# The two dense products around the experts: another order in w_out, and the first three w_pg tiles as plain fp32 products with four accumulators

### What does this kernel compute?

```python
c = jax.nn.silu(layernorm(c, conf_ln_g[l], conf_ln_b[l]))          # 1024 conformer channels
r_out = hs * jax.nn.gelu(l_gate)                                    # 1024 recurrent channels
h = h + jnp.concatenate([c, r_out], axis=-1) @ w_out[l]             # 2048 x 2048
h = h + hier_moe(rmsnorm(h, norm2_g[l]), w_grp[l], b_grp[l], w_rt[l], b_rt[l],
                 w_gate[l], w_up[l], w_down[l])                     # 32 experts, 400 MB of weights
gate = jax.nn.sigmoid(rmsnorm(h, ple_norm_g[l]) @ w_pg[l] + b_pg[l])  # 2048 x 2048
h = h + gate * (p[l] @ w_ple[l])
...
return rmsnorm(h, final_g), ...
```

### What was edited?

In `w_out`, the first three tiles first take the products of the seven blocks in `MIX_FIRST` (recurrent blocks 8 to 14), in three accumulators, and then, tile by tile, the nine blocks in `MIX_REST`. In `w_pg`, the first three tiles are plain fp32 products of the weights as they were loaded and of an unsplit copy `gx` of the scaled activations; the split of activations into `gx_hi` and `gx_lo` moves behind the squares, and the split products start with tile 3. The gate's accumulators rotate over four banks, the split of weights runs four tiles ahead instead of three, and VectorE makes a tile's remainder after the gate's last two steps instead of before them.

```diff
--- before.py
+++ after.py
@@ -37,7 +37,12 @@
 CH_EXP = 12
 NCH = E * CH_EXP
 PG_SLOTS = 4
-MIX_ORDER = list(range(TC, KD - 1)) + list(range(TC)) + [KD - 1]
+PG_PLAIN = 3
+GATE_BANK = (0, 1, 2, 6)
+BACK = {4: (0,), 5: (1, 2), **{m: (m - 3,) for m in range(6, KD)}}
+MIX_FIRST = list(range(TC, KD - 1))
+MIX_REST = list(range(TC)) + [KD - 1]
+MIX_ORDER = MIX_FIRST + MIX_REST
 GATE_ORDER = [k for u in range(KD // 2) for k in (u, u + KD // 2)]
 
 
@@ -411,6 +417,14 @@
 
     def hi_slot(t):
         return t % PG_SLOTS if t < KD else PG_HI[t % PG_SLOTS]
+
+    def split_count(t):
+
+        return t + 1 if t < KD else t + 1 - PG_PLAIN
+
+    def gx(i):
+
+        return ring[:, Y_SLOTS[i // 7], i % 7 * TOK:(i % 7 + 1) * TOK]
 
     def tile_view(t):
         v = a["w_out" if t < KD else "w_pg"].rearrange("l (k p) c -> p (l k) c", p=P)
@@ -747,23 +761,8 @@
             if 26 <= n < 30:
                 var(n - 26)
 
-        def high_high(t, n, ks, ready):
-            for i, k in enumerate(ks):
-                if ready:
-                    pe.wait_ge(ready, i + 1)
-                pe.matmul(ps[:, n % 3, 0:TOK], ring_r[:, hi_slot(t), k, :], gate_hi(t)[:, k, :], start=(i == 0), stop=False)
-
-        def low_high(t, n, ks):
-            for k in ks:
-                pe.matmul(ps[:, n % 3, 0:TOK], ring_r[:, lo_slot(t), k, :], gate_hi(t)[:, k, :], start=False, stop=False)
-
-        def high_low(t, n, ks, ready):
-            for i, k in enumerate(ks):
-                if ready:
-                    pe.wait_ge(ready, i + 1)
-                mm = pe.matmul(ps[:, n % 3, 0:TOK], ring_r[:, hi_slot(t), k, :], gate_lo(t)[:, k, :], start=False,
-                               stop=(i == KD - 1))
-            mm.then_inc(acc_full, 1)
+        def acc_bank(n):
+            return n % 3 if n < CT_PG else GATE_BANK[(n - CT_PG) % 4]
 
         def gate_hi(t):
             return x_hi if t < KD else gx_hi
@@ -773,8 +772,8 @@
 
         def split_product(t, n, ks, ready):
 
-            out = ps[:, n % 3, 0:TOK]
-            pe.wait_ge(w_lo_ready, t + 1)
+            out = ps[:, acc_bank(n), 0:TOK]
+            pe.wait_ge(w_lo_ready, split_count(t))
             for i, k in enumerate(ks):
                 if ready:
                     pe.wait_ge(ready, i + 1)
@@ -784,6 +783,34 @@
                 mm = pe.matmul(out, w_lo, gate_hi(t)[:, k, :], start=False, stop=(i == KD - 1))
             mm.then_inc(acc_full, 1)
 
+        def first_high(t, n):
+
+            pe.wait_ge(w_hi_ready, t + 1)
+            for i, k in enumerate(MIX_FIRST):
+                if t == 0:
+                    pe.wait_ge(mix_hi_ready, i + 1)
+                pe.matmul(ps[:, acc_bank(n), 0:TOK], ring_r[:, hi_slot(t), k, :], x_hi[:, k, :], start=(i == 0), stop=False)
+            pe.wait_ge(w_lo_ready, split_count(t))
+            for k in MIX_FIRST:
+                pe.matmul(ps[:, acc_bank(n), 0:TOK], ring_r[:, lo_slot(t), k, :], x_hi[:, k, :], start=False, stop=False)
+
+        def first_low(t, n):
+            for i, k in enumerate(MIX_FIRST):
+                if t == 0:
+                    pe.wait_ge(mix_lo_ready, i + 1)
+                pe.matmul(ps[:, acc_bank(n), 0:TOK], ring_r[:, hi_slot(t), k, :], mix_lo[:, k, :], start=False, stop=False)
+
+        def rest_product(t, n):
+            out = ps[:, acc_bank(n), 0:TOK]
+            for i, k in enumerate(MIX_REST):
+                if t == 0:
+                    pe.wait_ge(mix_lo_ready, len(MIX_FIRST) + i + 1)
+                w_hi, w_lo = ring_r[:, hi_slot(t), k, :], ring_r[:, lo_slot(t), k, :]
+                pe.matmul(out, w_hi, x_hi[:, k, :], start=False, stop=False)
+                pe.matmul(out, w_hi, mix_lo[:, k, :], start=False, stop=False)
+                mm = pe.matmul(out, w_lo, x_hi[:, k, :], start=False, stop=(i == len(MIX_REST) - 1))
+            mm.then_inc(acc_full, 1)
+
         def turn_rows(m):
 
             pe.wait_ge(h_added, m + 1)
@@ -813,13 +840,21 @@
                 last = turn(ps[0:r, 5 + j // 4, (j % 4) * P:(j % 4 + 1) * P], src, r)
             last.then_inc(tail_turned, 1)
 
+        for m in range(2):
+            pe.wait_ge(acc_free, CT_OUT + m - 3 + 1)
+            first_high(m, CT_OUT + m)
+        for m in range(2):
+            first_low(m, CT_OUT + m)
+        pe.wait_ge(acc_free, CT_OUT)
+        first_high(2, CT_OUT + 2)
+        first_low(2, CT_OUT + 2)
         for m in range(KD):
             n = CT_OUT + m
             if m < 3:
-                pe.wait_ge(acc_free, n - 3 + 1)
+                rest_product(m, n)
             else:
                 pe.wait_ge(h_added, m - 3 + 1)
-            split_product(m, n, MIX_ORDER, mix_lo_ready if m == 0 else None)
+                split_product(m, n, MIX_ORDER, None)
             if m >= 1:
                 logits(m - 1)
                 turn_rows(m - 1)
@@ -1028,27 +1063,24 @@
                 last = turn(ps[0:r, 3 + m % 2, c * P:(c + 1) * P], hT[:, m, c * P:c * P + r], r)
             last.then_inc(h3_turned, 1)
 
-        pe.wait_ge(w_hi_ready, KD + 1)
-        high_high(KD, CT_PG, GATE_ORDER, gx_hi_ready)
-        pe.wait_ge(w_lo_ready, KD + 1)
-        low_high(KD, CT_PG, GATE_ORDER)
-        pe.wait_ge(w_hi_ready, KD + 2)
-        high_high(KD + 1, CT_PG + 1, GATE_ORDER, None)
-        pe.wait_ge(w_lo_ready, KD + 2)
-        low_high(KD + 1, CT_PG + 1, GATE_ORDER)
-        high_low(KD, CT_PG, GATE_ORDER, gx_lo_ready)
-        high_low(KD + 1, CT_PG + 1, GATE_ORDER, None)
+        for m in range(PG_PLAIN):
+            pe.wait_ge(*landed("tile", KD + m))
+            for i, k in enumerate(GATE_ORDER):
+                if m == 0:
+                    pe.wait_ge(gx_ready, i + 1)
+                mm = pe.matmul(ps[:, GATE_BANK[m], 0:TOK], ring[:, lo_slot(KD + m), k * P:(k + 1) * P], gx(i),
+                               start=(i == 0), stop=(i == KD - 1))
+            mm.then_inc(acc_full, 1)
         pe.wait_ge(sq3_summed, KD)
         pe.matmul(ps[:, 7, 0:TOK], ones[:, :], acc3[:, :], start=True, stop=True).then_inc(sum3_full, 1)
-        for m in range(2, KD):
-            if m >= 3:
-                pe.wait_ge(z3_ready, m - 3 + 1)
-            split_product(KD + m, CT_PG + m, GATE_ORDER, None)
-            if m >= 3:
-                turn_back(m - 3)
-        turn_back(KD - 3)
-        turn_back(KD - 2)
-        turn_back(KD - 1)
+        for m in range(PG_PLAIN, KD):
+            if m >= 4:
+                pe.wait_ge(z3_ready, m - 4 + 1)
+            split_product(KD + m, CT_PG + m, GATE_ORDER, gx_lo_ready if m == PG_PLAIN else None)
+            for b in BACK.get(m, ()):
+                turn_back(b)
+        for m in range(KD - 3, KD):
+            turn_back(m)
         pe.wait_ge(sq4_summed, KD)
         for c in range(3):
             r = ROWS[c]
@@ -1240,19 +1272,19 @@
                 take_y(i, extra)
         act.wait_ge(extra_done, 1)
 
-        round_weights(KD)
         for i, k in enumerate(GATE_ORDER):
             act.wait_ge(main["added"], UNITS * (E - 1) + i // 2 + 1)
-            act.activation(gx_hi[:, k, :], hT[:, k, :], ACT.Copy, scale=vT[:, V_PN + k:V_PN + k + 1])\
-                .then_inc(gx_hi_ready, 1)
-            if i == 3:
-                round_weights(KD + 1)
+            act.activation(gx(i), hT[:, k, :], ACT.Copy, scale=vT[:, V_PN + k:V_PN + k + 1]).then_inc(gx_ready, 1)
         act.dma_start(ring[:, FING_SLOT, :], a["final_g"].partition_broadcast(P)).then_inc(fing_loaded, 16)
-        round_weights(KD + 2)
         for i, k in enumerate(GATE_ORDER):
             if i >= 2:
                 act.wait_ge(sq3_summed, i - 1)
             act.activation(sqt[:, i % 2, :], hT[:, k, :], ACT.Square).then_inc(sq3_ready, 1)
+            if i == 7:
+                round_weights(KD + PG_PLAIN)
+        for i, k in enumerate(GATE_ORDER):
+            act.wait_ge(gx_ready, i + 1)
+            act.activation(gx_hi[:, k, :], gx(i), ACT.Copy).then_inc(gx_hi_ready, 1)
         act.wait_ge(ms_ready, 3)
         act.activation(rbt[:, :], rbt[:, :], ACT.Sqrt).then_inc(root_ready, 1)
 
@@ -1268,8 +1300,8 @@
             act.wait_ge(z3_ready, m + 1)
             act.activation(zt[:, m % 2, :], zt[:, m % 2, :], ACT.Sigmoid, bias=vT[:, V_BPG + m:V_BPG + m + 1])\
                 .then_inc(sig_ready, 1)
-            if m + 3 < KD:
-                round_weights(KD + m + 3)
+            if m + 4 < KD:
+                round_weights(KD + m + 4)
             if m:
                 square4(m - 1)
         square4(KD - 1)
@@ -1431,7 +1463,7 @@
 
         def rest_weights(t):
 
-            dve.wait_ge(w_hi_ready, t + 1)
+            dve.wait_ge(w_hi_ready, split_count(t))
             lo = ring_r[:, lo_slot(t), :, :].rearrange("p k c -> p (k c)")
             hi = ring_r[:, hi_slot(t), :, :].rearrange("p k c -> p (k c)")
             dve.tensor_tensor(lo, ring[:, lo_slot(t), :], hi.bitcast(F32), ALU.subtract).then_inc(w_lo_ready, 1)
@@ -1474,7 +1506,8 @@
             dve.wait_ge(mix_hi_ready, i + 1)
```

(22 more changed lines are left out.)

### What did one profiled run look like?

The page is one execution under the profiler, slowest core; times in us unless marked ns, Lnnn a source line. Parts: engine busy times, 40 slices in busy tenths (PEclk is TensorE's granted clock), DMA queues, the critical chain, the costliest instruction groups (busy, mean ns, idle before and its releaser), DMA issues.

```text
span 1544.8 us, 18186 instructions
## 1 busy us (share of the span) xinstructions
PE 1426.0 (92%) x7555; PEld 814.2 (53%) x7555; DVE 633.8 (41%) x1233; ACT 238.8 (15%) x387; POOL 128.2 (8%) x113
## 2 busy tenths in 40 slices
PE   6999998999999999989999989999999899988996
PEld 4888887788865333333333333333333333335895
DVE  4698743654463323223222322322232232227565
ACT  4100155533310000000000000000000000005433
POOL 2000000133100000000000000000000000003232
PEclk9999999999999999999999999999999999999998
DMA  9935340254559999999999999999999999995551
GB/s 286 276 139 207 117 110 1 62 142 136 220 206 384 421 421 421 422 420 421 421 421 421 421 421 420 421 421 421 421 422 420 420 422 420 421 417 165 150 162 57
DMA packets 149853, 482.67 MB, mean 312 GB/s; under 512 B 8313, under 2 KB 90785, under 8 KB 99682
## 3 DMA queue, kind: packets, MB, share of 16 engines
q1 hardware_dynamic: 148426, 475.46, 78.8%
q0 software_dynamic: 912, 2.89, 0.7%
q10 hardware_dynamic: 432, 3.15, 0.5%
HBM read 479.06 MB, written 3.42 MB: 312 GB/s over the span
## 4 chain that ended last, share of the span: by engine, by line
PE 46%; DMA 43%; DVE 5%; ACT 4%; issue 1%; POOL 1%; DVEq 0%; ACTq 0%; SPq 0%; POOLq 0%
DMA ring<-in_w_up_dram 42%; PE ps L654 15%; PE ps L948 13%; PE ps L970 3%; PE ps L782 2%; PE ps L784 2%; PE ps L783 2%; ACT ring_r L1118 2%; DVE ring_r L1437 2%; PE ps L912 1%; POOL acc L554 1%; PE ps L630 1%; DVE zt L1731 1%; PE ps L668 1%; PE ps L803 1%
## 5 line engine op out<-in xcount | busy, mean ns | idle before, releaser
L948 PE MATMUL ps<-ring,xwin 128*64 128x512 f32 x1984 | 456.2, 600 | 62.9 <-DMA ring<-in_w_up_dram 62.8
L1665 DVE TENSOR_TENSOR hT<-hT,ps 128x528 f32<-128x528 f32 x256 | 171.5, 701 | 380.2 <-PE ps L912 378.9
L948 PEld LDWEIGHTS ps<-ring,xwin 128*64 128x64 f32 x1984 | 152.9, 137 | 320.2 <-issue 320.2
L654 PE MATMUL ps<-xT,ring 128*128 128x264 f32 x1024 | 233.1, 390 | 0.0
L970 PE MATMUL ps<-ring,hid 128*64 128x512 f32 x1024 | 228.5, 599 | 0.0
L654 PEld LDWEIGHTS ps<-xT,ring 128*128 128x128 f32 x1024 | 196.4, 192 | 34.1
L912 PE MATMUL ps<-sel,ysb 64*128 64x264 f32 x1024 | 162.7, 418 | 1.5 <-DVE ysb L1657 0.8
L912 PEld LDWEIGHTS ps<-sel,ysb 64*128 64x128 f32 x1024 | 87.2, 185 | 114.1 <-issue 100.8
L970 PEld LDWEIGHTS ps<-ring,hid 128*64 128x64 f32 x1024 | 71.0, 137 | 140.3 <-issue 129.6
L1213 ACT ACTIVATE sgl<-ps 64x512 f32<-64x512 f32 x32 | 18.8, 588 | 571.8 <-PE ps L948 571.8
L598 POOL COPY xwin<-xTs 128x1024 f32 x31 | 32.4, 1046 | 844.3 <-PE ps L948 824.5
(11 more groups left out here) (323 smaller groups left out, 1220.0 us busy)
## 6 DMA issues: line engine op xcount, KB each, us to landing
ring<-in_w_gate_dram SPq DMA_DIRECT2D x128, 1024.0 KB, 26.4
ring<-in_w_up_dram SPq DMA_DIRECT2D x128, 1024.0 KB, 26.0
ring<-in_w_down_dram SPq DMA_DIRECT2D x128, 1024.0 KB, 26.4
ring<-in_w_in_dram SPq DMA_DIRECT2D x32, 512.0 KB, 8.8
ring<-in_w_in_dram SPq DMA_DIRECT2D x16, 1024.0 KB, 7.8
ring<-in_w_out_dram SPq DMA_DIRECT2D x16, 1024.0 KB, 5.9
ring<-in_w_pg_dram SPq DMA_DIRECT2D x16, 1024.0 KB, 6.0
ring<-in_w_ple_dram SPq DMA_DIRECT2D x2, 1024.0 KB, 6.2
```

The costliest lines, as they stand in the source:

```text
L654: mm = pe.matmul(ps[:, n % 3, 0:TOK], w, rhs[:, k, :], start=(k == 0), stop=(k == kt - 1))
L948: mm = pe.matmul(ps[part * WIN:(part + 1) * WIN, 0, :], window(k), weights(2 * j + part)[:, kk * F:(kk + 1) * F], start=(k == 0), stop=(k ...
L1665: dve.tensor_tensor(pair, pair, ps[:, b:b + 2, 0:TOK], ALU.add).then_inc(sems["added"], 1)
```

### What were the times without the change?

| | before |
|---|---|
| time, median of 3 | 1544.65 us (1544.58 to 1548.73) |
| the profiled execution's own time | 1546.77 us |
| its span | 1544.8 us |
| TensorE busy | 1426.0 us (92%) |
| VectorE busy | 633.8 us (41%) |
| ScalarE busy | 238.8 us (15%) |
| GpSimd busy | 128.2 us (8%) |
| mean granted clock | 0.986 of full speed |
| chain that ended last | TensorE 46%, DMA 43%, VectorE 5%, ScalarE 4% |

### Faster or slower?

Run time stayed within half a per cent, down by 0.29%.

The kernel after takes 1542.26 us (median of 10 runs, 1540.48 to 1543.55) against 1546.65 us of the kernel before, timed beside it (10 runs, 1544.58 to 1548.73): the ratio is 0.9971, with a 95% interval of 0.9963 to 0.9978. That is 4.4 us less, 0.29%. The prediction was 1534 us, between 1529 and 1540 us; against the 1544.65 us that it started from, it had promised 10.5 us. The direction was right, the size was more than twice the measured one, and the measured time lies above the range.

The account below looks back on a forecast made before the run. TensorE was taken to bound both places, by waits rather than by work. 4 us from w_out plus 6.5 us from w_pg made 10.5 us off 1544.65 us: 1534 us, between 1529 and 1540 us.

Parts of the forecast that it names:

- the recurrent products of tiles 1 and 2: In w_out: some 42 recurrent matmuls fill TensorE's wait, three tiles end near 301.3 instead of 305.9, about 4 us saved.
- The saving passes through the expert stream undiminished: After w_out: the experts' stream starts from there, so all of it moves earlier by the roughly 4 us saved.
- Three plain fp32 tiles: Start of w_pg: 7.3 us each against 5.8 split, without waiting; then a 3 us stand, tile 4 starting where tile 3 did.
- One tile of the loop: In w_pg: tile 4 starts where tile 3 did, so one tile of the loop, 6.3 us, is gone.
- The sum: Whole kernel: 4 us from w_out and 6.5 us from w_pg make 10.5 us saved.
- The shorter round of VectorE and ScalarE: In the w_pg loop: remainder behind the gate takes 0.9 us off each round, losing small waits, perhaps 0.5 us more.
- The strongest way to a slower kernel: Both places: clock at half for long stretches, over 1.5 us a tile of dearer plain work, 1549 us; chance of slower 0.03.

### Why was the prediction right in direction and wrong in size?

The main cause: the change as a whole was predicted to save 10.5 us and saved 4.4 us, because TensorE stands for 5.92 us after the sixth gate tile (tile 5), waiting for VectorE to empty a PSUM bank, and loses 2.2 us more there. The prediction had nothing for this place. With the transposes spread to one block of the output for each tile, each block from the third on one tile later, and nothing else altered, the kernel took 1534.79 us, 11.3 us less than before, with no such wait in its trace. That this is so near the predicted 10.5 us is in part luck: in the traces its `w_out` part gained 3.6 us where 4 were predicted, and its `w_pg` part 9.4 us (134.97 us against 144.37) where 6.5 were.

- *w_out: the recurrent products of tiles 1 and 2 fill the time in which TensorE waits for the conformer blocks, about 4 us.* Right, with one reading wrong. The trace has 3.64 us from the last gate to the last tile, 3.65 us with this half alone, which timed 2.35 us faster (0.07% to 0.25%). The clock was below full speed after the change, as was allowed for (0.80 on average from 284 to 288 us, 0.85 from 288 to 294 us, behind an idle time of 0.97 us). But it had been lower before: 0.54 from 288 to 294 us, behind a stand of 1.70 us and matmuls in groups of three. So tile 0 ended near 295 us before, and not near 293.5 us, where the prediction put it, right behind the last remainder.
- *The saving passes through the expert stream undiminished.* Right: 989.6 us from the last `w_out` tile to the last expert's product after, 989.8 before.
- *Three plain fp32 tiles at 7.3 us each cost less than two split tiles that wait for squares and remainders, and the split of tile 4 then makes TensorE stand for 3 us, so that tile 4 starts where tile 3 did.* Right. The plain tiles took 21.4 us, the stand was 3.45 us, and tile 4 started 38.6 us after the last expert's product, where tile 3 had started after 38.3 us. At the end of tile 4 the kernel was 6.25 us ahead; 6.3 had been predicted. That the two agree so closely is luck: a tile of the loop takes 6.55 us here, and tile 4 started 0.3 us later than tile 3 had.
- *One tile of the loop, 6.3 us, is then gone for good.* This is the step that failed. The sum stopped at tile 4, and took the rest of the loop to be the old one. But the change also puts the transposes of two blocks behind tile 5. The second goes into the bank that block 0 came out in; VectorE, which was still working off the first gates and began tile 4's 7.4 us after TensorE had ended that tile, takes block 0 back only after that gate and the 2.29 us remainder of tile 8, which waited 0.90 us more for ScalarE's rounding. From the end of tile 4 to the end of tile 6 it was 21.26 us, against 13.16 us with the blocks spread. With the double turn kept and only VectorE's order changed, so that it takes the block before it makes the remainder, the wait was 2.70 us and the kernel took 1539.99 us.
- *The shorter round of VectorE and ScalarE gives perhaps 0.5 us.* Under-sized, and not even counted in full: the sum took 6.5 us for this half, though 6.3 and 0.5 are 6.8. Before, VectorE and ScalarE set the round: transposes start 6.92 us apart, after a small wait of 0.19 us each. After, TensorE sets it, at 6.55 us, without a wait. VectorE alone could go round in 5.54 us, as it does in two rounds of the kernel with the transposes spread, while it is still behind: the remainder now comes behind the gate's last steps, and VectorE waits 0.90 us for the rounding in the first rounds, where it waited 2.39 us before. Over the nine tiles from 6 to 15 that gave back 2.8 us (1.91 behind to 0.91 ahead). Timeline of the kernel before, then of the kernel after, two neighbouring turns of the loop in each:

```profile
1479.67 0.41 PE L629 MATMUL ps<-ident,hT 128*128 128x128 f32 x2 [0.19 <-DVE ring L1720]
...
1486.59 0.41 PE L629 MATMUL ps<-ident,hT 128*128 128x128 f32 x2 [0.19 <-DVE ring L1720]
```

```profile
1478.57 0.38 PE L643 MATMUL ps<-ident,hT 128*128 128x128 f32 x2
...
1485.12 0.38 PE L643 MATMUL ps<-ident,hT 128*128 128x128 f32 x2
```

- *The strongest way to a slower kernel: half clock for long stretches, and dearer plain tiles.* It did not come about as told. In `w_out` the clock was higher than before the change. In `w_pg` it stayed full through all three plain tiles, and fell only behind the stands in the loop: to 0.73 on average in 1438 to 1442 us and to 0.50 in 1454 to 1458 us. The Trainium skill, "TensorE: Matmul & The Clock Gate", in its Part 1 on the clock gate, says that the array's clock halves when it has been idle and comes back with sustained work. This trace agrees: matmuls start 0.12 us apart before the 5.92 us stand, 0.22 us apart after it, and 0.12 us apart again from 1460.7 us on.

One small thing stays open. In the three traces that have both halves of the change, the last gate of `w_in` comes at 283.1 to 283.4 us, and in the traces of the kernel before and of each half alone at 281.8 to 281.95 us, though the code up to there is the same. A part of it (0.4 to 0.7 us) arises in the very first weight loads (tile 0 of `w_in` is taken at 38.9 to 39.1 us instead of 38.4 to 38.5), and 0.8 us between 258 and 268 us, where the clock dips in all of them, and deeper in these three. Each of these is one profiled execution, and executions of one kernel differ by up to 4 us. It was not tested; it could be the 1 us by which the two stages of the traces (3.64 and 1.72 us) exceed the 4.4 us of the medians.

### What carries over to other kernels?

When a change moves a pipeline's stages against each other, write out what each engine's queue holds until the new steady state is reached, not only to the first tile that comes earlier: the gain of a whole tile was lost at the one place where the new schedule caught up with a double step. Before two steps are put together to catch up, ask which buffer the second one needs and what stands ahead of its release in the other engine's queue. A lag of one more tile was enough here: it left one more block for the end, where the stretch from the last tile to the end of the program grew from 16.3 to 16.7 us, and saved 8 us in the loop.

### What did the runs show of the hardware beyond the forecast?

- A stand of 2.2 us was enough here for the lower clock to follow. Before the change TensorE, after the dense products of tile 2, stood 2.24 us for tile 3's remainder; the granted clock was 1.00 on average from 1434 to 1438 us and 0.59 from 1438 to 1442 us, between full speed (2.4 GHz) and half (1.2 GHz), and matmuls started 0.22 us apart instead of 0.12 us until 1442.0 us. TensorE's row in the timeline of the kernel before:

```profile
1438.77 0.56 PE L782 MATMUL ps<-gx_hi,ring_r 128*128 128x264 f32 x1 [2.24 <-DVE ring_r L1437]
```

  With VectorE's order changed, TensorE stood 2.70 us behind tile 5, and the granted clock was 0.59 on average from 1454 to 1458 us. Through three plain fp32 tiles without a pause, 21.4 us long, it was 1.00.
- Before, the remainders of the activations slow down when GpSimd's additions run beside them. VectorE's and GpSimd's rows in the timeline of the kernel before:

```profile
1410.48 1.70 DVE L1297 SCALAR_TENSOR_TENSOR gx_lo<-hT,vT,gx_hi 128x264 fp32r<-128x264 f32 x4
...
1413.81 0.84 POOL L551 COPY acc<-sqt 128x264 f32<-128x264 f32 x1 [83.88 <-ACT sqt L1255]
1414.30 10.52 DVE L1297 SCALAR_TENSOR_TENSOR gx_lo<-hT,vT,gx_hi 128x264 fp32r<-128x264 f32 x12
```

Four take 1.70 us, 0.43 each; twelve beside GpSimd take 10.52 us, 0.88 each. After, where they are another instruction (a plain subtraction) and come when GpSimd has nearly finished, sixteen take 6.14 us, 0.38 each; one of them, beside GpSimd's last addition, took 0.98 us, and the median is 0.42 us. The Trainium skill, "SBUF — State Buffer", section "Who interferes with whom", says that a VectorE instruction with two SBUF inputs contends with a GpSimd instruction that reads SBUF. The two traces agree. No run moved the additions alone. The prediction counted the slow stretch of before only as a wait; with the split behind the squares it is nearly gone.
